# Two experts of a pair run as fourteen steps on end in a mixture-of-experts stage

### Which function is being tuned?

```python
def swiglu(h, w_gate, w_up, w_down):
    return (jax.nn.silu(h @ w_gate) * (h @ w_up)) @ w_down

def moe_swiglu(h, w_router, w_gate, w_up, w_down):
    ...
    for e in range(N_EXPERTS):                       # 8
        out = out + gates[..., e:e + 1] * swiglu(h, w_gate[e], w_up[e], w_down[e])
    return out
# w_gate[e], w_up[e]: 1024 x 3584; w_down[e]: 3584 x 1024
```

### What does the change do?

The six paired items are taken out of `item` and put into a function `pair` on each engine and on the queue of transfers. In it the second item's first gate and up products stand in front of the first item's last down products, as between any two steps, and the combine of the first item stands one step later, between gate and up. The order of the four sums is also changed in all items (quarter 3, which lies in a bank that the down products need, comes first, with a semaphore of its own; the other three signal `acc_rest`).

```diff
 transfers
+            def pair(e0, e1, turns):
+                gu(e0, 0, U_MOE, turns)
+                with sp.Fori(1, FE_STEPS) as f:
+                    gu(e0, f, U_STEP, turns + f)
+                    dn(e0, f - 1, U_STEP + 4, turns + f)
+                gu(e1, 0, U_STEP, turns + FE_STEPS)
+                dn(e0, FE_STEPS - 1, U_STEP + 4, turns + FE_STEPS)
+                with sp.Fori(1, FE_STEPS) as f:
+                    gu(e1, f, U_STEP, turns + FE_STEPS + f)
+                    dn(e1, f - 1, U_STEP + 4, turns + FE_STEPS + f)
+                dn(e1, FE_STEPS - 1, U_TAIL, turns + (2 * FE_STEPS - 1))
 ScalarE, in pair
+                steps_of(turns, 2, FE_STEPS + 1)
+                half = turns + (FE_STEPS + 1)
+                round_hi(U_STEP + 1, half)
+                y_high(i + 1, turns + FE_STEPS, U_STEP + 5)
+                round_hi(U_STEP + 2, half)
+                turned_hi(half)
...
 VectorE, in item (and in the first step of pair)
                 take_lo(U_STEP + 1, turns + 1)
                 dve.wait_ge(S["comb_done"], i + 2)
+                add_quarter(3, before).then_inc(S["acc_added"], 1)
                 add_quarter(0, before)
+                take_lo(U_STEP + 2, turns + 1)
                 add_quarter(1, before)
-                take_lo(U_STEP + 2, turns + 1)
-                add_quarter(2, before)
-                add_quarter(3, before).then_inc(S["acc_added"], 1)
+                add_quarter(2, before).then_inc(S["acc_rest"], 1)
 VectorE, in pair
+                steps_of(turns, 2, FE_STEPS + 1)
+                half = turns + (FE_STEPS + 1)
+                take_lo(U_STEP + 1, half)
+                y_low(i + 1)
+                take_lo(U_STEP + 2, half)
+                turned_lo(half)
+                take_lo(U_STEP + 3, half)
+                dve.wait_ge(S["comb_done"], i + 3)
+                add_quarter(3, 0).then_inc(S["acc_added"], 1)
+                add_quarter(0, 0)
+                take_lo(U_STEP + 4, half)
+                add_quarter(1, 0)
+                add_quarter(2, 0).then_inc(S["acc_rest"], 1)
+                take_lo(U_STEP + 5, half)
+                take_lo(U_STEP + 6, half)
+                product(half + 1, U_STEP, half)
+                steps_of(turns, FE_STEPS + 2, 2 * FE_STEPS)
...
 TensorE, in pair
+                steps_of(turns, 2, FE_STEPS, 0)
+                half = turns + FE_STEPS
+                turn_product(half)
+                gate_up(U_STEP, half, 1)
+                down(U_STEP + 4, half, half)
+                turn_product(half + 1)
+                gate_up(U_STEP, half + 1, 1, (0,))
+                pe.wait_ge(S["acc_rest"], i + 1)
+                combine(i + 1, 0)
+                gate_up(U_STEP, half + 1, 1, (1,))
+                pe.wait_ge(S["acc_added"], i + 2)
+                down(U_STEP + 4, half + 1, half + 1, True)
+                steps_of(turns, FE_STEPS + 2, 2 * FE_STEPS, 1)
+                turn_product(turns + 2 * FE_STEPS)
+                pe.wait_ge(S["acc_rest"], i + 2)
+                gather(g)
+                down(U_TAIL, turns + (2 * FE_STEPS - 1), turns + 2 * FE_STEPS)
 
             with pe.Fori(0, PAIRS) as j:
-                item(j * 2, j * (2 * FE_STEPS), 0, 1, k=j + 1, held=j * 4 + 4)
-                item(j * 2 + 1, j * (2 * FE_STEPS) + FE_STEPS, 1, 0, g=j + 2)
+                pair(j * 2, j * (2 * FE_STEPS), j + 1, j + 2, j * 4 + 4)
```

More of the change, by code:

```diff
@@ L303, in trunk @@
                 "tab_in tab_out top_done top_exp turned unit_used vcol_ready vcol_t vrow_in "
-                "w_done wdt_hi_done xg_hi_done xg_lo_done y_clear acc_added gcur_done wdt_in wdt_lo_done win_evac win_in cmask_ready bias_made wr_in wr_ready "
+                "w_done wdt_hi_done xg_hi_done xg_lo_done acc_rest y_clear acc_added gcur_done wdt_in wdt_lo_done win_evac win_in cmask_ready bias_made wr_in wr_ready "
                 "x_in x_ready xg_ready xs_copied xs_turned y_copied y_pe yhi ylo "
@@ L415, in item @@
                 dn(e, FE_STEPS - 1, U_MOE + 4, turns + (FE_STEPS - 1))
-            with sp.Fori(0, 1) as zero:
-                item(zero, zero * FE_STEPS)
+            def pair(e0, e1, turns):
[9 more added lines that the diff above has]
+                dn(e1, FE_STEPS - 1, U_TAIL, turns + (2 * FE_STEPS - 1))
+            with sp.Fori(0, PAIRS) as j:
+                pair(j * 2, j * 2 + 1, j * (2 * FE_STEPS))
+            item(2 * PAIRS, 2 * PAIRS * FE_STEPS)
             sp.wait_ge(S["items_ready"], 1)
             n_items = sp.value_load(items[0:1, 12:13], min_val=N_EXPERTS, max_val=MAX_ITEMS)
-            with sp.Fori(1, n_items) as i:
+            with sp.Fori(2 * PAIRS + 1, n_items) as i:
                 e = sp.value_load(items[0:1, bass.ds(i, 1)], min_val=0, max_val=N_EXPERTS - 1)
@@ L959, in turned_hi, with y_high @@
                 A(eT_hi[:, :, :], B[4][:, :].rearrange("p (k s) -> p k s", k=4), ACT.Copy).then_inc(S["ehi"], 1)
-            def y_high(i, turns):
-                used(act, U_MOE - 1, turns)
+            def y_high(i, turns, u=U_MOE - 1):
+                used(act, u, turns)
                 act.wait_ge(S["comb_done"], i + 1)
@@ L1005, in item, with steps_of, pair @@
                 round_hi(U_MOE + 1, turns + FE_STEPS)
+            def steps_of(turns, f0, f1):
+                with act.Fori(f0, f1) as f:
+                    done = turns + f
+                    round_hi(U_STEP + 1, done)
+                    round_hi(U_STEP + 2, done)
+                    turned_hi(done)
+                    for n in range(3, 7):
+                        round_hi(U_STEP + n, done)
+                    silu(U_STEP, done)
+            def pair(i, turns, k, g):
+                round_hi(U_MOE + 2, turns)
+                round_hi(U_MOE + 3, turns)
+                y_high(i, turns)
+                round_hi(U_MOE + 4, turns)
+                silu(U_MOE, turns)
+                round_hi(U_STEP + 1, turns + 1)
+                round_hi(U_STEP + 2, turns + 1)
+                act.wait_ge(S["selT_done"], k)
+                A(selT[:, :, :], B[2][:, :].rearrange("p (s t) -> p s t", s=2), ACT.Copy).then_inc(S["selT_copied"], 1)
+                turned_hi(turns + 1)
+                for n in range(3, 7):
+                    round_hi(U_STEP + n, turns + 1)
+                silu(U_STEP, turns + 1)
+                steps_of(turns, 2, FE_STEPS + 1)
[4 more added lines that the diff above has]
+                turned_hi(half)
+                for n in range(3, 7):
+                    round_hi(U_STEP + n, half)
+                silu(U_STEP, half)
+                steps_of(turns, FE_STEPS + 2, 2 * FE_STEPS)
+                round_hi(U_TAIL + 1, turns + (2 * FE_STEPS - 1))
+                turned_hi(turns + 2 * FE_STEPS)
+                gather_evac(g)
+                round_hi(U_TAIL + 2, turns + (2 * FE_STEPS - 1))
+                round_hi(U_MOE + 1, turns + 2 * FE_STEPS)
             with act.Fori(0, PAIRS) as j:
-                item(j * 2, j * (2 * FE_STEPS), k=j + 1)
-                item(j * 2 + 1, j * (2 * FE_STEPS) + FE_STEPS, g=j + 2)
+                pair(j * 2, j * (2 * FE_STEPS), j + 1, j + 2)
             item(2 * PAIRS, 2 * PAIRS * FE_STEPS, k=PAIRS + 1)
@@ L1629, in item @@
                     dve.wait_ge(S["selT_done"], k)
-                    dve.wait_ge(S["acc_added"], i + 1)
+                    dve.wait_ge(S["acc_rest"], i + 1)
                     dve.tensor_copy(gcur[:, :, :], gat[:, :, bass.ds(cols, 2)]).then_inc(S["gcur_done"], 1)
@@ L1650, in item, with steps_of, pair @@
                 take_lo(U_MOE + 1, turns + FE_STEPS)
+            def steps_of(turns, f0, f1):
+                with dve.Fori(f0, f1) as f:
+                    done = turns + f
+                    take_lo(U_STEP + 1, done)
+                    take_lo(U_STEP + 2, done)
+                    turned_lo(done)
+                    for n in range(3, 7):
+                        take_lo(U_STEP + n, done)
+                    product(done + 1, U_STEP, done)
+            def pair(i, turns, k, g):
+                take_lo(U_MOE + 2, turns)
+                take_lo(U_MOE + 3, turns)
+                y_low(i)
+                take_lo(U_MOE + 4, turns)
+                product(turns + 1, U_MOE, turns)
+                take_lo(U_STEP + 1, turns + 1)
+                dve.wait_ge(S["comb_done"], i + 2)
+                add_quarter(3, 1).then_inc(S["acc_added"], 1)
+                add_quarter(0, 1)
+                take_lo(U_STEP + 2, turns + 1)
+                add_quarter(1, 1)
+                add_quarter(2, 1).then_inc(S["acc_rest"], 1)
+                turned_lo(turns + 1)
+                take_lo(U_STEP + 3, turns + 1)
+                dve.wait_ge(S["selT_done"], k)
+                dve.wait_ge(S["acc_rest"], i + 1)
+                dve.tensor_copy(gcur[:, :, :], gat[:, :, bass.ds(i, 2)]).then_inc(S["gcur_done"], 1)
+                build_sel(i + 2)
+                for n in range(4, 7):
+                    take_lo(U_STEP + n, turns + 1)
```

(43 more changed lines are left out.)

### What does the profiler show before the change?

One profiled execution on the slowest core, in us unless ns is written; L12 is line 12 of the kernel. 1 busy time (PEld: TensorE's weight loads), 2 busy tenths in 40 slices (PEclk: granted clock), 3 DMA queues, 4 the chain that ended last, 5 costly groups with the idle time before them and its releaser, 6 DMA issues.

```text
span 1704.1 us, 22330 instructions
## 1 busy us (share of the span) xinstructions
PE 1588.5 (93%) x8179; PEld 1353.0 (79%) x8179; DVE 1292.4 (76%) x1188; ACT 1064.6 (62%) x1021; POOL 70.1 (4%) x99
## 2 busy tenths in 40 slices
PE   6998889999798688999999999999999999999986
PEld 6987779998697367887888878888878888878875
DVE  4698645555644747888888888889889889889884
ACT  5564354444644545776777776777767777767764
POOL 3061010000000010000000000000000000000000
PEclk9997699999999877999999999999999999999998
DMA  8430266654545034999998999999999999999950
GB/s 302 147 119 30 94 173 210 197 172 156 183 137 193 6 106 138 381 372 319 380 373 306 378 373 327 383 357 319 382 358 338 376 332 356 375 340 343 382 213 25
DMA packets 201691, 445.28 MB, mean 261 GB/s; under 512 B 7182, under 2 KB 29946, under 8 KB 201642
## 3 DMA queue, kind: packets, MB, share of 16 engines
q1 hardware_dynamic: 199434, 437.34, 72.2%
q0 software_dynamic: 2208, 7.27, 1.8%
HBM read 443.51 MB, written 1.08 MB: 261 GB/s over the span
## 4 chain that ended last, share of the span: by engine, by line
PE 80%; DVE 12%; ACT 4%; issue 3%; DMA 1%; DVEq 0%; SPq 0%; POOL 0%; ACTq 0%
PE bank L1677 78%; DVE lo L1041 4%; ACT hi L636 2%; PE bank L2096 1%; ACT xn L650 1%; DVE kT L1340 1%; DMA raw<-in_e_w_in 1%; DVE xn L1089 1%; DVE acc L1604 1%; DVE nmax L1469 1%; DVE sc L1467 0%; DVE eT_lo L1589 0%; PE bank L1998 0%; DVE cout L1248 0%; ACT hT_hi L673 0%
## 5 line engine op out<-in xcount | busy, mean ns | idle before, releaser
L1041 DVE TENSOR_TENSOR lo<-raw,hi 128x2048 fp32r<-128x2048 f32 x415 | 950.5, 2295 | 244.0 <-ACT hi L636 243.7
L636 ACT ACTIVATE hi<-raw 128x2048 fp32r<-128x2048 f32 x415 | 795.5, 1918 | 383.7 <-PE bank L1677 380.8
L1677 PE MATMUL bank<-hi,he_hi 128*128 128x512 f32 x896 | 355.1, 396 | 1.7 <-DVE he_lo L1578 1.0
L1677 PE MATMUL bank<-hi,he_lo 128*128 128x512 f32 x896 | 350.0, 391 | 0.0
L1677 PE MATMUL bank<-lo,he_hi 128*128 128x512 f32 x896 | 349.7, 390 | 0.0
L1677 PEld LDWEIGHTS bank<-hi,he_hi 128*128 128x128 f32 x896 | 168.8, 188 | 37.8 <-DVE lo L1041 3.2
L1677 PEld LDWEIGHTS bank<-hi,he_lo 128*128 128x128 f32 x896 | 168.6, 188 | 35.9
L1677 PEld LDWEIGHTS bank<-lo,he_hi 128*128 128x128 f32 x896 | 169.0, 189 | 33.7
L1677 PE MATMUL bank<-hi,eT_hi 128*128 128x512 f32 x448 | 177.0, 395 | 8.2 <-DVE eT_lo L1589 8.0
L1677 PE MATMUL bank<-hT_hi,hi 128*128 128x256 f32 x640 | 182.8, 286 | 0.6 <-DVE lo L1041 0.6
L1677 PE MATMUL bank<-hT_lo,hi 128*128 128x256 f32 x640 | 182.0, 284 | 0.0
(11 more groups left out here) (388 smaller groups left out, 1591.0 us busy)
## 6 DMA issues: line engine op xcount, KB each, us to landing
raw<-in_o_w_exp_gate SPq DMA_DIRECT2D x112, 1024.0 KB, 5.3
raw<-in_o_w_exp_up SPq DMA_DIRECT2D x112, 1024.0 KB, 5.4
raw<-in_o_w_exp_down SPq DMA_DIRECT2D x112, 1024.0 KB, 5.4
raw<-in_e_w_in SPq DMA_DIRECT2D x16, 1024.0 KB, 7.0
raw<-in_o_w_qkv SPq DMA_DIRECT2D x12, 1024.0 KB, 5.1
raw<-in_e_w_ffn_gate SPq DMA_DIRECT2D x11, 1024.0 KB, 5.4
raw<-in_e_w_ffn_up SPq DMA_DIRECT2D x11, 1024.0 KB, 5.3
raw<-in_e_w_ffn_down SPq DMA_DIRECT2D x11, 1024.0 KB, 4.9
```

Of the source, the lines that this page charges most:

```text
L636: A(hi[u % SPLIT][:, :], raw[u % RAW][:, :], ACT.Copy).then_inc(S["hi_ready"], 1)
L1041: TT(lo[u % SPLIT][:, :], raw[u % RAW][:, :], hi[u % SPLIT][:, :].bitcast(F32), ALU.subtract).then_inc(S["lo_ready"], 1)
L1677: return pe.matmul(o, l, r, start=first, stop=last, skip_group_check=True)
```

### How fast was the old version?

| what | value |
|---|---|
| time, median of 3 | 1706.67 us (1702.96 to 1707.99) |
| the profiled execution's own time; its span | 1705.88 us; 1704.1 us |
| busy in the span: TensorE, VectorE, ScalarE | 1588.5 us (93%), 1292.4 us (76%), 1064.6 us (62%) |
| granted TensorE clock, mean | 0.954 |
| chain that ended last, by engine | PE 80%, DVE 12%, ACT 4%, issue 3%, DMA 1% |
| one step of an item, 831.78 to 848.57 us: TensorE, VectorE, ScalarE busy | 16.79, 14.86, 12.46 of 16.79 us |
| the same step: transfers | 379 GB/s, mean busy share of the DMA engines 1.03 |
| one transfer of 1 MB of expert weights, issue to landing (median) | 5.3 to 5.4 us |

### Faster or slower?

Change in run time: -0.88%.

| | before | after |
|---|---|---|
| time, median of 6 runs each | 1707.25 us | 1691.89 us |
| ratio, 95% interval | | 0.9912 (0.9898 to 0.9925) |
| the same again, 11 runs before and 6 after | 1706.40 us | 1693.68 us |
| ratio, 95% interval | | 0.9919 (0.9905 to 0.9933) |
| profiled execution, its span | 1705.88, 1704.1 us | 1690.16, 1688.4 us |

What follows compares the result with a forecast made beforehand. TensorE was taken to set the expert stage's time, some 16.8 us a step. Idle 6.0 plus clock 3.2 less 0.6 given back made 8.6 us off 1706.7: 1698.0 us, range 1693.5 to 1703.5.

Steps and rivals of the forecast that it cites:

- fuller step: Step behind a pair's middle, with y_lo, four sums and eight combine matmuls added: allowed 0.2 us a pair, 0.6 us, given back.
- Idle time: Middles of three pairs: gate and up products cover TensorE's wait for the split, taking off 3 x 2.0 = 6.0 us.
- Clock: 72 products behind two of the three pair waits: without idle, no clock dip, another 2 x 1.6 = 3.2 us off.
- VectorE's sum of 18.9 us against TensorE's 18.6 us: Fuller step: VectorE 14.9 us plus y_lo and four sums; TensorE 16.8 us plus eight combine matmuls; lo arrives just in time.
- The strongest way to the other side: Fuller step: VectorE and transfers bring waits for lo of 3 us or more a pair, clock dips behind; nothing gained, 1710 us.

### Why was the prediction right or wrong?

The forecast was 1698 us, 8.6 us less than 1706.7. Measured were 1691.89 and, a second time, 1693.68 us, 15.4 and 12.7 us less than the kernel before beside them. The direction and the main mechanism were right; the size was too small, and the first median lay below the range of 1693.5 to 1703.5 us, the second just inside it. The step that failed is the price of what goes away in the middle of a pair: 6.0 us were forecast besides the clock and 8.2 us came, of which 1.5 us are a wait that the forecast put at nothing. The fuller step that was to give 0.6 us back gave back nothing, and item 6 gained 1.9 us that were not forecast.

The main cause of the gain is that TensorE no longer stands idle while ScalarE and VectorE split the last product of a pair's first item. With a wait of 2.1 us put back at that place alone, three times, the changed kernel took 1702.4 us; the three pairs, 733.1 us long in the changed kernel and 744.5 us before, then took 743.4 us.

- **Idle time, forecast 3 x 2.0 = 6.0 us.** Right in kind, too small in size: this is the term that was mis-sized. At the middle where the clock did not fall, the pair became 247.09 - 244.33 = 2.8 us shorter, and 8.2 us of the gain of the three pairs are left when the clock's 3.2 us are taken off. Each wait of 1.95 us cost 2.2 us, since the first product started 2.55 us after the first transpose in place of 0.35 us. The other 0.5 us a pair are a second wait, for a low part of the weights, 29 us later, where VectorE had the four sums to do. The profile before had it, as 0.7 us in three times, and the forecast left it out: it let the combine and the sums move one step later and counted no gain from that. With the large wait put back and the sums left at their later place the small wait stayed away; with the large wait filled with other work and the sums at their old place it stayed. The 72 products behind the large wait ran at the same rate in both kernels where the clock did not fall, 16.46 us from start to start.
- **Clock, forecast 2 x 1.6 = 3.2 us.** Right. With eight matmuls of no use in each of the three waits, the kernel before kept the upper level there and its pairs took 741.3 instead of 744.5 us, 3.2 us less. Behind two of three waits of 1.95 us the granted clock had fallen to 0.50 of full speed for some 3 us; at the third it stayed up behind a wait of the same length. The Trainium skill, TensorE: Matmul & The Clock Gate, section "Why this matters for your kernels", tells to avoid idle gaps between bursts of matmuls, above a length that is greater than that of these waits, since the clock goes back to its lower level. The trace shows this fall at two of three middles, and behind gaps shorter than the page's.
- **Given back in the fuller step, forecast 0.6 us.** Wrong: it was nothing. 80 matmuls of that step ran in 18.17 us, 0.227 us each, with no wait. VectorE's sum of 18.9 us against TensorE's 18.6 us was no obstacle. In its timeline it is idle for only 0.20 us between 784.3 and 805.2 us, and has idle moments of 0.3 to 0.4 us between its subtractions in the steps on either side; that these and the three split buffers take the surplus up was not tried by a run.
- **Item 6, not in the forecast.** It was taken to stay as it was, and became 1.9 us shorter, in all traces of kernels with the pairs run through (122.0 to 122.1 us against 123.9 us in the four traces with the old pairs). About 0.3 us of it is a shorter wait, 1.86 instead of 2.13 us: in the kernel before, ScalarE started the rounding ahead of it 0.3 us later. The rest, 1.6 us, is a fall of the clock which is missing (0.83 granted over the 10 us around the wait before, 1.00 after). What keeps the clock up there is open. Falls of the clock further ahead do not decide it: with the waits of the pairs filled item 6 kept its own fall, and with the waits of the pairs put back it had none. The length alone does not decide it for every place, since waits of 1.95 and of 2.13 us in the middle of pair 1 brought no fall. An attempt to bring item 6's wait back to its old length reached 1.90 us, and no dip came.
- **The strongest way to the other side**, that transfers and VectorE would turn the idle time into waits for low parts, did not happen. Transfers ran at 352 to 364 GB/s around the middles, and no wait for a low part of the weights was left.

In the traces 8.2 + 3.2 + 1.9 = 13.3 us are accounted for, between the two measured differences. What is left, up to 3 us either way, is luck and no part of the change: the start of the expert stage fell at 658.3 and 661.5 us in two executions of the changed kernel and at 661.2 and 658.4 us in two of the kernel before. In these four, an early start went with a granted clock of 0.69 to 0.70 over 640 to 655 us and a late one with 0.50. The kernel before, late, then the kernel after, early:

```profile
640.00:655.00 15.00, 10.36 (x44) 9.31 (x45) 9.54 (x40) 4.31 (x7) 0.00 (x0) 0.50 0.00 0
```

```profile
640.00:655.00 15.00, 10.36 (x45) 9.14 (x46) 8.76 (x35) 5.31 (x7) 0.00 (x0) 0.70 0.00 0
```

The new order of the sums, which the change also brings to all items, is worth nothing that can be seen: alone in the kernel before it gave a ratio of 0.9991 (0.9981 to 1.0001).

### What carries over to other kernels?

Where the limiting engine waits for the split or copy of its own last result, put the next group's independent work in front of it; price the wait from the start of the last work to the start of the next, add the small waits behind it that the same move takes away, and then the clock; the waits view alone gave 1.95 us where the pair became 2.8 us shorter. A single step in which a helper engine had a little more to do than the limiting engine (18.9 against 18.6 us), with lighter steps on either side, cost nothing here. To know the clock's part by itself, fill the wait with useless matmuls and compare the stage's length.

### What did the runs show of the hardware?

- Idle stretches of TensorE of 1.95 to 2.13 us were enough to bring the granted clock from 1.00 to 0.50 for some 3 us, beginning 0.4 to 1.4 us after matmuls had started again (in the kernel before at about 774.8 us behind a start at 773.42 us, and at about 1269.6 us behind one at 1269.19 us, read from the granted clock in stretches of 0.5 us); this cost 1.6 us each time. Not all did: the wait in the middle of pair 1, 1.95 us long in three traces and 2.13 us in a fourth, brought none.
- The dips of the kernel before stood in the same places in both of its traces and in the one with only the sums reordered, though the start of the stage moved by 3 us. In these traces they follow the schedule and are no scatter between runs.
- Transfers went on at 368 and 391 GB/s while TensorE stood and then ran again at 771.5 to 774.6 us, and the stage without the waits ran at 352 to 364 GB/s over 30 us; no wait of TensorE in the expert stage is put down to a transfer.
